# Gated linear attention in steps of four heads, a slot-to-token map kept on the chip, and all gathers of the expert sum issued at once

**Trace summary.** One profiled execution on the slowest core, in us unless ns is written; L12 is line 12 of the kernel. 1 busy time (PEld: TensorE's weight loads), 2 busy tenths in 40 slices (PEclk: granted clock), 3 DMA queues, 4 the chain that ended last, 5 costly groups with the idle time before them and its releaser, 6 DMA issues. The chain is left out here.

```text
span 2998.7 us, 27965 instructions
## 1 busy us (share of the span) xinstructions
PE 2693.0 (90%) x9664; PEld 1422.2 (47%) x9665; DVE 1005.2 (34%) x2328; ACT 649.5 (22%) x1403; POOL 265.8 (9%) x421
## 2 busy tenths in 40 slices
PE   8998798999999999987899997759997889949995
PEld 3446454444444344444564774434444447524443
DVE  1102652011366477312518322311113246231113
ACT  2211573000011100022623002301111327321110
POOL 0000120000100000000100000031111003121101
PEclk9996899999999999998999559979998989979997
DMA  4623100222144444400000003449723100048933
GB/s 166 173 74 123 33 16 3 81 84 84 56 196 168 191 173 169 186 36 29 1 1 0 1 3 123 196 162 366 270 91 117 46 1 2 1 176 317 368 128 119
DMA packets 53120, 339.62 MB, mean 113 GB/s; under 512 B 9002, under 2 KB 11932, under 8 KB 35598
## 3 DMA queue, kind: packets, MB, share of 16 engines
q1 hardware_dynamic: 32430, 274.43, 24.4%
q0 software_dynamic: 13088, 36.85, 3.5%
q10 hardware_dynamic: 7488, 26.84, 2.2%
HBM read 296.80 MB, written 40.24 MB: 112 GB/s over the span
## 5 line engine op out<-in xcount | busy, mean ns | idle before, releaser
L189 PE MATMUL banks<-H,ring 128*128 128x512 f32 (+3 forms) x1840 | 764.1, 573 | 31.9 <-ACT H L230 18.0
L189 PEld LDWEIGHTS banks<-H,ring 128*128 128x128 f32 (+1 forms) x1840 | 350.8, 191 | 436.5 <-issue 421.6
L189 PE MATMUL banks<-gate_up_w,H 128*128 x800 | 354.2, 596 | 0.0
L189 PEld LDWEIGHTS banks<-gate_up_w,H 128*128 128x128 f32 x800 | 149.5, 192 | 168.7 <-issue 168.6
L189 PE MATMUL banks<-hidden,ring 128*128 128x512 f32 x512 | 221.8, 594 | 1.6 <-PEq L358 1.6
L189 PE MATMUL banks<-down_w,hid_t 128*128 x400 | 180.0, 593 | 2.0 <-DVE hid_t L2253 2.0
L189 PEld LDWEIGHTS banks<-hidden,ring 128*128 128x128 f32 x512 | 96.9, 190 | 126.0 <-issue 126.0
L2246 DVE TENSOR_TENSOR hid<-silu_a,banks 128x256 f32<-128x256 f32 x50 | 21.1, 422 | 327.4 <-ACT silu_a L2315 228.5
L189 PE MATMUL banks<-ring,H 128*128 128x128 f32 (+3 forms) x480 | 121.2, 415 | 2.6 <-PEq L535 2.6
L423 DVE SCALAR_TENSOR_TENSOR mlp_down_scaled<-ring,silu_c,mlp_down_scaled 128x512 f32<-128x512 f32 x168 | 121.6, 766 | 3.0
L189 PEld LDWEIGHTS banks<-down_w,hid_t 128*128 128x128 f32 x400 | 76.0, 190 | 97.0 <-issue 97.0
(11 more groups left out here) (384 smaller groups left out, 3246.9 us busy)
## 6 DMA issues: line engine op xcount, KB each, us to landing
ring<-in_weights SPq DMA_DIRECT2D x70, 2048.0 KB, 10.0
gate_up_w<-in_experts SPq DMA_DIRECT2D x32, 2048.0 KB, 13.6
down_w<-in_experts SPq DMA_DIRECT2D x32, 1024.0 KB, 9.4
y_rows<-H ACTq DMA_DIRECT2D x50, 512.0 KB, 9.2
bias_tables<-bias_table SPq DMA_DIRECT2D x1, 6400.0 KB
h_rows<-rt_rows SPq DMA_DIRECT2D x10, 512.0 KB, 5.5
bias_tiles<-bias_tables SPq DMA_DIRECT2D x12, 256.0 KB, 2.9
X<-in_xT SPq DMA_DIRECT2D x4, 512.0 KB, 6.6
```

Source lines behind the costliest of these rows:

```text
L189: last = pe.matmul(out, lhsT, rhs, start=n == 0, stop=n == len(pairs) - 1)
```

**Starting point.**

| | us |
|---|---|
| median of 3 runs | 3004.16 (3003.93 to 3006.94) |
| the profiled execution, its own time | 3000.43 |
| its span | 2998.7 |
| PE busy | 2693.0 (90%) |
| PE weight loads busy (overlap PE) | 1422.2 (47%) |
| DVE busy | 1005.2 (34%) |
| ACT busy | 649.5 (22%) |
| POOL busy | 265.8 (9%) |
| mean granted TensorE clock | 0.922 of full |

**Computes.**

```python
def step(s, blk):                      # gated linear attention, one chunk
    qc, kc, vc, gc = blk
    b = jnp.cumsum(gc, axis=2)
    o = jnp.einsum('bhtk,bhkv->bhtv', qc * jnp.exp(b), s)
    ...
    att = jnp.einsum('bhtk,bhsk,bhtsk->bhts', qc, kc, decay)
    o = o + jnp.einsum('bhts,bhsv->bhtv', att, vc)
    b_end = b[:, :, -1:, :]
    s = jnp.exp(b_end[:, :, 0, :, None]) * s + jnp.einsum('bhsk,bhsv->bhkv', kc * jnp.exp(b_end - b), vc)
    return s, o
...
def hier_moe(h, wg, bg, we, be, w_gate, w_up, w_down):
    ...
    g_idx = jnp.argmax(g_logits, axis=-1)
    ...
    top_p, top_i = lax.top_k(jax.nn.softmax(e_sel, axis=-1), MOE_TOPK)
    top_p = top_p / jnp.sum(top_p, axis=-1, keepdims=True)
    ...
    for g in range(MOE_GROUPS):
        a = jnp.einsum('nd,edf->nef', h, w_gate[g])
        u = jnp.einsum('nd,edf->nef', h, w_up[g])
        hid = jax.nn.silu(a) * u * combine[:, g, :, None]
        out = out + jnp.einsum('nef,efd->nd', hid, w_down[g])
    return out
```

**Change tried.** The two directions of the gated attention become one block of 12 steps that alternates between the directions; a step handles all four heads of one chunk, so one instruction of DVE masks, empties or updates what four did. The state update matmul loads only the 64 key columns of its head, and the last chunk of each direction makes no update. In `route` the ranking takes fewer, other DVE operations; the scatter into the DRAM list is replaced by one-hot matrices (slot to tile, slot to row) made by DVE and multiplied on PE, and the product is the list, kept in SBUF. The row stores are issued after the load of the first expert only; the second expert's load follows them, and the third's follows their landing, since its place serves as the rows' buffer. The gathers of the expert rows take their indices from SBUF. In `combine_pairs` every token tile has its own buffers, all gathers are issued one behind the other, and the first product of the weighted sum moves from DVE to ACT.

Most of the lines taken away are cut from the diff; they stand in the kernel above.

```diff
@@ -1535,107 +1535,147 @@
         f[name].advance(count)
...
+def gla_chunks(core, GV, GO, bufs, rates, space):
     nc, f = core.nc, core.flags
...
     NCH = T // P
...
+    views = [[b[:, :].rearrange("p (a t) -> p a t", a=2) for b in bufs[z]][2:] for z in range(2)]
+    orders = [4, 5, 0, 1, 2, 3], [5, 4, 3, 2, 1, 0]
+    masks = core.const("causal_st"), core.const("anti_st")
+    steps = [(z, n, orders[z][n]) for n in range(NCH) for z in range(2)]
+    N = len(steps)
+    touched = {}
+    for i, (z, n, c) in enumerate(steps):
+        touched.setdefault(c, []).append(i)
+    state = space[:, 0:4 * P].rearrange("p (z a v) -> p z a v", z=2, a=2)
+    keys = space[:, 4 * P:8 * P].rearrange("p (s a v) -> p s a v", s=2, a=2)
+    att = space[:, 8 * P:20 * P].rearrange("p (s g a t) -> p s g a t", s=3, g=2, a=2)
+    def rows_of(h):
+        return slice(64 * (h % 2), 64 * (h % 2) + 64)
+    with nc.Block("gla") as block:
         @block.tensor
         def _(pe):
             def scores(i):
...
+                z, n, c = steps[i]
+                EQ, EK0, EK1, QB, KE = views[z]
+                if i:
+                    pe.wait_ge(f["weighted"].sem, f["weighted"].value(i))
+                for a in range(2):
+                    for half, EK in enumerate((EK0, EK1)):
+                        for g in range(2):
+                            rows = rows_of(g)
+                            last = pe.matmul(core.bank(g, P, 64, P * a + 64 * half),
+                                             EK[rows, a, c * P:(c + 1) * P],
+                                             EQ[rows, a, c * P + 64 * half:c * P + 64 * half + 64], start=True,
+                                             stop=True)
+                            if a == 1 and half == 1:
+                                last.then_inc(f["scored"].sem, 1)
+                if n == NCH - 1:
+                    return
+                if i:
+                    pe.wait_ge(f["copied"].sem, f["copied"].value(i))
+                for a in range(2):
+                    last = pe.transpose(core.bank(2, P, P, P * a), KE[:, a, c * P:(c + 1) * P],
+                                        core.const("ident"))
+                last.then_inc(f["turned"].sem, 1)
+            def updates(i):
+                z, n, c = steps[i]
+                if n == NCH - 1:
+                    return
+                pe.wait_ge(f["copied"].sem, f["copied"].value(i + 1))
+                if i:
+                    pe.wait_ge(f["added"].sem, f["added"].value(i))
+                for a in range(2):
+                    for g in range(2):
+                        rows, h = rows_of(g), 2 * a + g
+                        pe.matmul(core.psum[rows, 3, P * a:P * a + P],
+                                  keys[:, i % 2, a, rows], GV[:, c, h * P:(h + 1) * P], start=True, stop=True)\
+                            .then_inc(f["summed"].sem, 1)
             def values(i):
...
+                z, n, c = steps[i]
+                QB = views[z][3]
                 pe.wait_ge(f["weighted"].sem, f["weighted"].value(i + 1))
                 if i >= 2:
                     pe.wait_ge(f["emptied"].sem, f["emptied"].value(i - 1))
...
                 if n:
...
+                    pe.wait_ge(f["added"].sem, f["added"].value(i - 1))
+                for h in range(4):
+                    a, g, rows = h // 2, h % 2, rows_of(h)
+                    out = core.bank(4 + 2 * (i % 2) + g, P, P, P * a)
+                    last = pe.matmul(out, GV[:, c, h * P:(h + 1) * P], att[:, i % 3, g, a, :], start=True, stop=n == 0)
+                    if n:
+                        last = pe.matmul(out, state[rows, z, a, :], QB[rows, a, c * P:(c + 1) * P], start=False,
+                                         stop=True)
                 last.then_inc(f["attended"].sem, 1)
...
+            scores(0)
+            for i in range(N):
+                if i + 1 < N:
+                    scores(i + 1)
+                updates(i)
+                values(i)
         @block.scalar
         def _(act):
...
+            for i in range(N - 2):
+                act.wait_ge(f["turned"].sem, f["turned"].value(i + 1))
+                if i >= 2:
+                    act.wait_ge(f["summed"].sem, f["summed"].value(4 * (i - 1)))
+                act.activation(keys[:, i % 2, :, :].rearrange("p a v -> p (a v)"),
+                               core.bank(2, P, 2 * P), ACT.Copy).then_inc(f["copied"].sem, 1)
         @block.vector
         def _(dve):
             def masked(i):
...
+                dve.wait_ge(f["scored"].sem, f["scored"].value(2 * i + 2))
                 if i >= 3:
                     dve.wait_ge(f["attended"].sem, f["attended"].value(i - 2))
...
+                mask = masks[steps[i][0]].rearrange("p (g a t) -> p g a t", g=1, a=1).broadcast_to([P, 2, 2, P])
+                ps = core.psum[:, 0:2, 0:2 * P].rearrange("p g (a t) -> p g a t", a=2)
+                dve.tensor_tensor(att[:, i % 3, :, :, :], mask, ps, ALU.mult).then_inc(f["weighted"].sem, 1)
+            def updated(i):
+                z, n, c = steps[i]
+                if n == NCH - 1:
+                    return
+                dve.wait_ge(f["summed"].sem, f["summed"].value(4 * i + 4))
+                u = core.bank(3, P, 2 * P)
+                if n == 0:
+                    last = dve.tensor_copy(state[:, z, :, :].rearrange("p a v -> p (a v)"), u)
+                else:
+                    dve.wait_ge(f["attended"].sem, f["attended"].value(i + 1))
+                    for a in range(2):
+                        last = dve.scalar_tensor_tensor(out=state[:, z, a, :], in0=state[:, z, a, :],
+                                                        scalar=rates[z][:, 1, a * NCH + c:a * NCH + c + 1],
+                                                        in1=u[:, P * a:P * a + P], op0=ALU.mult, op1=ALU.add)
+                last.then_inc(f["added"].sem, 1)
             def out(i):
...
+                z, n, c = steps[i]
                 dve.wait_ge(f["attended"].sem, f["attended"].value(i + 1))
...
+                dst = GO[:, :, c * P:(c + 1) * P].rearrange("p (a g) t -> p g a t", g=2)
+                ps = core.psum[:, 4 + 2 * (i % 2):6 + 2 * (i % 2), 0:2 * P].rearrange("p g (a t) -> p g a t", a=2)
+                if touched[c][0] == i:
                     last = dve.tensor_copy(dst, ps)
                 else:
+                    dve.wait_ge(f["emptied"].sem, f["emptied"].value(touched[c][0] + 1))
                     last = dve.tensor_tensor(dst, dst, ps, ALU.add)
                 last.then_inc(f["emptied"].sem, 1)
...
-            for z in range(2):
-                gla_chunks(core, z, GV, GO, bufs[z], rates[z], state, keys, att)
+            gla_chunks(core, GV, GO, bufs, rates, core.H[:, :, :].rearrange("p k t -> p (k t)"))
...
+ROUNDER = 12582912.0
...
@@ -1866,12 +1909,18 @@
                                             core.H[:, k, t * P:(t + 1) * P], core.const("ident"))
                     last.then_inc(f["rows_turned"].sem, 1)
...
+                pe.wait_ge(f["made"].sem, f["made"].value(1))
                 pe.matmul(core.bank(1, P, 16 * NT), core.const("causal_st"),
                           both[:, :, :].rearrange("p t e -> p (t e)"), start=True, stop=True)
                 pe.matmul(core.bank(2, P, 16 * NT), core.const("ones"),
                           both[:, :, :].rearrange("p t e -> p (t e)"), start=True, stop=True)\
                     .then_inc(f["turned"].sem, 1)
+                for t in range(NT):
+                    pe.wait_ge(f["hid_ready"].sem, f["hid_ready"].value(t + 1))
+                    for z in range(2):
+                        last = pe.matmul(core.bank(0, P, TILES), to_row[:, z, t, :], to_tile[:, z, t, :],
+                                         start=t == z == 0, stop=t == NT - 1 and z == 1)
+                last.then_inc(f["hid_turned"].sem, 1)
             @block.vector
             def _(dve):
@@ -1881,26 +1930,21 @@
                 def pick(best, scores, out):
                     step(dve.tensor_tensor(tmp4[:, :, :], scores, over(best, 4), ALU.is_equal))
...
+                    step(dve.tensor_tensor(tmp4[:, :, :], tmp4[:, :, :],
+                                           first_of_4[:, :, :].broadcast_to([P, NT, 4]), ALU.mult))
+                    step(dve.tensor_reduce(best4[:, :, :], tmp4[:, :, :], AX.X, ALU.max))
+                    step(dve.tensor_tensor(out, tmp4[:, :, :], over(best4[:, :, :], 4), ALU.is_equal))
                 dve.memset(before[:, 0, :], 0.0).then_inc(f["gate_up"].sem, 1)
                 dve.memset(turn[:, :, :], 0.0).then_inc(f["down_done"].sem, 1)
                 scaled_h.vector(dve)
...
                 dve.wait_ge(f["products_done"].sem, f["products_done"].value(1))
                 for t in range(NT):
                     last = dve.tensor_tensor(L[:, t, :], core.bank(0, P, 20, 20 * t),
                                              core.param("router_b", 20 * l, 20), ALU.add)
```

(109 more changed lines are left out.)

118 lines of the change are left out of this document (13 added, 105 removed).

**Outcome.** Change in run time: -4.2%.

| | before | after |
|---|---|---|
| median, us | 3005.55 (3003.93 to 3008.17) | 2877.88 (2875.86 to 2882.36) |
| ratio after to before | | 0.9576, 95% interval 0.956 to 0.9593 |
| profiled execution, us | 3000.43 | 2882.36 |
| its span, us | 2998.7 | 2880.6 |
| mean granted TensorE clock | 0.922 | 0.945 |

The account below looks back on a forecast made before the run. Attention was taken as bound by PE, routing by chains. Gains of 21 (attention), 25 and 13 (routing), 8 and 4 us (expert sums) total 71 us: 3004 becomes 2933 us, range 2890 to 2958 us.

Parts of the forecast that it names:

- What bounds the attention: Gated attention: bound by PE, 146.5 us for 48 head steps, so saving DVE instructions there is worth nothing by itself.
- What the attention gains at the same clock: Gated attention: 6 us from 8 updates left out, 15 us from half-width weight loads and fewer waits; 21 us in all.
- The clock: Gated attention: if PE's denser stream were granted the full clock, 30 us more; left out of the sum.
- Routing: Routing, bound by chains: shorter row-buffer wait, fewer DVE steps, no scatters; net 25 us first layer, 13 us second.
- Expert sums: Weighted expert sums: a product off DVE and gathers no longer waiting; 8 us less first layer, 4 us second.
- Expert tiles and the rest: Expert tiles, clear of the changed stages: stay as they are, no gain counted.
- The rival: Gated attention: PE waits for DVE and ACT every step, 18.5 us instead of 12.2; kernel 3012 us; slower given 0.02.

**Why the prediction was wrong in size.**

The prediction said faster, 2933 us, and the kernel takes 2878 us. It gained 128 us where 71 were counted. The main cause of the measured gain is PE's stream in the gated attention, which went from 146.5 to 59.3 us; that is 87 of the 118 us between the two profiled executions. Of the 87, 48 come from a cheaper stream at the same clock and 39 from the full clock. The sum closes: 71 us counted, 27 missed in the stream and 39 in the clock, less 10 that routing and expert sums fell short of the 50 counted for them, make 127. Whole kernels say the same of the rest of the change: the new attention alone took 2914 us in its one execution with the full clock, 36 us more than the full kernel.

- **What bounds the attention: right.** It was said to be bound by PE, with DVE's savings worth nothing. PE is busy for 40.0 of 40 us before and 39.98 after.
- **What the attention gains at the same clock: the term was mis-sized, 21 us against 48.** With the new attention alone, in an execution that stayed at a granted clock of 0.50, it took 98.5 us. The prediction counted 6 us for updates left out and 15 us for half-width loads and fewer waits. The waits were worth nothing: with fulfilled waits put back into the new kernel ahead of each head's matmuls the attention took 98.6 us. Alternating the two halves of the array, which the prediction feared could cost the whole gain, was worth 7.4 us (105.9 us without it). The rest is in the small groups of instructions. Before, four score instructions took 1.04 us and two updates 0.72, each between groups of another shape. In the new stream sixteen scores take about 1.9 us and eight updates 1.05, where four heads had needed 4.2 and 2.9. Over the stage, as an estimate from these rows, that is 26 us in the scores, 18 in the updates that stay and 6 in those left out, less some 4 us that the other instructions of a step take longer. With the updates at their old width, but still together, eight took 1.70 us. So 0.65 us of their gain in a step is width and 1.2 comes with standing together. It was not a hidden wait for DVE: in the old kernel at the full clock the same head step took 1.83 us instead of 3.22, with DVE's instructions at 0.29 and 0.30 us each. That the change of shape between small groups is what cost the time fits these rows, but the old grouping was not tried within the new step, so this mechanism is argued, not shown.
- **The clock: the step that failed.** The prediction left the full clock out of its sum and named it as 30 us that it could give. It was granted in all nine executions of the new kernel (by the trace in two, by time and mean clock in seven) and gave 39 us: at 0.50 the new attention took 98.5 us, at 1.00 59.3. What lets the clock stay is in the new stream. Given a dense start of 24 PE instructions, the old attention ran at 1.00 for 15 us and fell back to 0.50, twice in one kernel and with PE busy throughout; the new attention, with the same start and the rest of the kernel as before, took 2926 to 2935 us in all five executions and kept 1.00 to its end in the one that was profiled. The Trainium skill, TensorE: Matmul & The Clock Gate, in "What's actually happening", says that the default state is throttled and that activity releases the throttle. The trace agrees that a dense start brings 1.00, but it also shows a PE at 40.0 of 40 us busy that stays at 0.50: what the profile calls busy is not enough.
- **What stays open on the clock.** Without the dense start, the new attention alone kept 0.50 in three of four executions (2960 to 2967 us) and had 1.00 in one (2914 us), while the full kernel had 1.00 in nine of nine. In both, PE is idle for 3.4 us ahead of the stage, and the clock falls to 0.50 within its first steps, so the return to 1.00 hangs on something at the start that these runs do not isolate. The rest of the change is not enough to secure it: the full kernel with fulfilled waits added, its matmuls the same and in the same order, stayed at 0.50 in its one execution. It ran on the same chip as the new attention alone, and the repeats of the full kernel on another, so a part of the chip is not ruled out. How much of the 39 us would stay on every chip is open.
- **Routing: mechanism right, sizes a little high.** 25 and 13 us were counted, 21.8 and 8.4 measured. The wait for row buffers all but vanished: the ranking matmuls start at 1849.96, 1.3 us after their operand was ready, where they had waited 10.4 us. The missing part is the gather. From its issue at 1866.01 to PE's start at 1874.55 are 8.5 us, where it had been 4.6 us before (1974.28 to 1978.87); in the second layer it is 8.2 against 4.2. Three gathers are now issued one behind the other while the second and third experts' weights load, and the first expert tile needs the first one. During that wait the DMA engines are busy for 0.99 of the time at 413 GB/s, where it was 0.48 at 129 GB/s before (the rows stand below). So the delayed weight loads now meet the gather, which the prediction left at its old length. Which of the two slows it was not tried. The prediction also read the 33.69 us of idle PE as the 26.35 us after the first scatter's start; the idle begins 7.3 us ahead of it.
- **Expert sums: right, one size high.** 8 and 4 us were counted, 5.9 and 3.8 measured. The first weighted sum of a tile still waits for its gather.
- **Expert tiles and the rest: right.** They moved by +2.5 and +1.1 us, and the code ahead of the attention by +5.7 us in this pair of executions, within the spread of single executions of the same kernel (3001.77 to 3013.07 us before).
- **The rival: wrong.** PE was said to be able to wait for DVE in each of the 12 steps, as four heads share one PSUM buffer. It waits 0.27 us once, in the second step, and not in the middle steps, which take 5.1 us. The price put on it was also mis-added: 222 us in place of the 125.5 us that the forecast held for the attention makes 2933 into about 3030 us, not 3012.

The gather in the first layer: its issue in the kernel before (timeline of POOL), then a row of the windows table (us, then PE, PEld, DVE, ACT and POOL busy with counts, PEclk, DMA share, GB/s) from the issue to PE's start, before and after:

```profile
1974.28 1.01 POOL L2140 DMA_INDIRECT h_gathered<-h_rows,slot_tokens  x1 [0.30 <-issue]
```

```profile
1974.30:1978.80 4.50, 0.00 (x0) 0.00 (x0) 0.00 (x0) 0.00 (x0) 2.54 (x3) 0.50 0.48 129
```

```profile
1866.00:1874.50 8.50, 0.00 (x0) 0.00 (x0) 0.00 (x0) 0.55 (x1) 2.96 (x3) 0.50 0.99 413
```

The Trainium skill, TensorE: Matmul & The Clock Gate, "The mechanism" under "Part 3: Packing small matmuls", says that matmuls on different row groups run at the same time and that a weight load passes a running matmul only when the row group differs. The runs agree in direction: from start to start, in the second step and at half the clock, sixteen score instructions of 64 rows take 1.90 us alternated and 2.81 us not alternated, a factor of 1.5.

**What to carry to other kernels.**

Where a stage is bound by PE and its matmuls are small, count instructions and their start-to-start time, not busy time, and put matmuls of one shape together across heads. Ask of each transfer that is moved later what it will then meet. Read the granted clock of the stage by itself: a busy PE at 0.50 may be a stream that can't keep the full clock, and a changed stream can win twice. Where a gain hangs on the clock, time several executions and look at the clock of each, and a dense start added on purpose tells a stream that keeps the clock from one that loses it.

**What the runs showed of the hardware that was not expected.**

- The same attention code at a granted clock of 0.50 and of 1.00 took 98.5 and 59.3 us; with nothing else changed a kernel's executions fell at 2914 us (not profiled) and at 2960 to 2967 us.
- An update instruction with 64 stationary columns took 0.074 us from start to start at the full clock and 0.131 at half (0.59 and 1.05 us for eight); with 128 it took 0.111 and 0.213. Both stream 128 columns.
- Semaphore waits that were already fulfilled, put ahead of each head's matmuls, left the attention at 98.6 us against 98.5.
- About 23 us of added dense matmuls left the old kernel's time unchanged (ratio 0.9998), since they brought 15 us at the full clock in each of its two blocks.
